# Making the low part of each score chunk on Pool in two instructions of 512 columns

## The chip, the cores and the metric

The kernel runs on one core of one Trainium2 chip. Its time is device microseconds of one execution of the whole program, and the median of three runs is compared. A profile of one further execution shows when each instruction of each engine ran: PE is TensorE's matmuls and PEld its weight loads, DVE is VectorE, ACT is ScalarE, POOL is GpSimd, SP is the engine that issues most transfers.

## The reference

The reference is one layer of a streaming encoder, with 512 tokens of width 1024: norm and modulation, one projection, two kinds of attention merged by gates, and then PEER, which is where the change lies. PEER picks 16 experts for each of 8 heads of every token, out of 16384:

```python
qry = (h @ w_query).reshape(B, S, PEER_HEADS, 2, PEER_HALF)
sc = jnp.einsum('bshpd,hpnd->bshpn', qry, sub_keys)
top_s, top_i = lax.top_k(sc, K)
...
experts = (jnp.take_along_axis(top_i[..., 0, :], i1, axis=-1) * PEER_NKEYS
           + jnp.take_along_axis(top_i[..., 1, :], i2, axis=-1))
g = jax.nn.softmax(best.astype(jnp.float32), axis=-1).astype(h.dtype)
...
u = expert_u[et]
act = jax.nn.gelu(jnp.einsum('td,tkd->tk', xt, u), approximate=False) * gt
return jnp.einsum('tk,tkd->td', act, expert_v[et])
```

## The kernel before

For the first 352 tokens the kernel does not gather experts. It computes the score of every expert with every token: the 16384 rows of `expert_u` come in 128 chunks of 128 experts, each a tile of 128 partitions x 1024 columns. A matrix of gates, zero where an expert was not chosen, then weighs the gelus, and the sum over `expert_v` follows in the same chunks. For the other 160 tokens rows are gathered by indirect DMA, and VectorE makes a dot product of each row.

Products keep the precision of float32 by splitting an operand in a high and a low part and multiplying in three passes. For a score chunk c the steps are:

- SP loads the raw chunk into `ut`, a ring of four buffers (`u_load`, line 494).
- ACT rounds it to the high part `us[:, c % 2, 0]` (`u_high`, L1232), once the scores of chunk c - 2 are done, and in ACT's own order behind the gelu of that chunk (L1241).
- Pool subtracts, raw minus high, and so makes the low part `us[:, c % 2, 1]` (`u_low`, L607). This is the only thing that the change touches. Its semaphore is `u_split`.
- TensorE waits for `u_split` and makes the scores with 24 matmuls (`scores`, L967). It has two banks, and `us` two buffers.

Pool makes the low part of chunks 0 to 36 and 39 to 74, 73 in all; VectorE makes the others (L1649).

The order is written out by hand for each engine. Two stages matter here.

**Ranking stage** (about 405 to 657 us): for each of 8 heads TensorE does the head's query projection (L944), its key scores (L957), and four score chunks. VectorE ranks the key scores of the head (`rank`, lines 1681 to 1740, and `finish`, L1660 to L1672). Pool's order in a head is: low parts of two chunks with the product `index_pick` (L613) behind each, the low part of a query weight (`query_low`, L602, 2048 columns), low parts of two more chunks.

**Hot stage** (about 660 to 889 us, 36 chunks): the gate matrix is built from 96 groups of four tokens. For each group VectorE makes hot_i (L1779) and hot_j; an even group's hot_j has the gate in it (L1787, four instructions), an odd group's is plain (L1782) and ACT multiplies the gate in (`hot_gates`, L1339). Both read `iota`, which lies in PSUM. TensorE then does the group's matmuls (L1011) into one of four banks, and ACT copies them to a stage (L1353), from which SP stores the gates to DRAM. After the scores of each chunk TensorE does 3, 3 or 2 groups, in turn. VectorE stands five groups ahead in its program and has four hot buffers. Beside that it makes the dot products of 48 gathered rows (`dot`, L1655), one or two per chunk, ahead of the chunk's hot instructions. Pool's order per chunk is the low part and then the gathers (`gather`, L624), each of which waits for one of five row buffers.

Behind the hot stage the last piece of the gate matrix is stored, 4 MB in four transfers, while TensorE does nine more chunks of scores; from about 930 us on scores and value products alternate on TensorE, and from about 1300 us the value products stand alone.

Of the kernel before, what the change touches and what calls it, by code (L numbers as in the profile page):

```python
# [16 lines left out]
T = 512  # L17
# [10 lines left out]
RING = 4  # L28
# [36 lines left out]
ALU = mybir.AluOpType  # L65
ACT = mybir.ActivationFunctionType
F32 = mybir.dt.float32
# [90 lines left out]
def dots_beside(s):  # L158

    if s <= E_DOTS:  # L160
        return NE * s // E_DOTS
    return NE + MORE_DOTS * (s - E_DOTS) // (BESIDE - E_DOTS)
# [22 lines left out]
def build(nc, xT, small, consts, pos, w_ada, w_blocks, w_qry, skT, euT, ev, eu, gf_row, out):  # L185
    with ExitStack() as ctx:
# [49 lines left out]
        def carve(*shape, split=None, name=None):  # L236

            n = int(np.prod(shape))
            if split or name:
                a = nc.alloc_sbuf_tensor_at(split or name, [P, n], F32R if split else F32, offset=arena_at + 4 * top[0])[:]  # L240
            else:
                a = arena[:, top[0]:top[0] + n]
            top[0] += n
            assert top[0] <= ARENA, top[0]
            if len(shape) == 2:
                a = a.rearrange("p (a b) -> p a b", a=shape[0])
            if len(shape) == 3:
                a = a.rearrange("p (a b c) -> p a b c", a=shape[0], b=shape[1])
            return a
# [100 lines left out]
        us = carve(2, 2, DC * P, split="u_split")  # L350
# [5 lines left out]
        ut = carve(RING, DC * P, name="u_raw")  # L356
# [32 lines left out]
        def a_buffer(i):  # L389
# [13 lines left out]
        hi_ready, h_split, u_hi, u_split, v_hi, v_split, a_split = map(sem, (  # L403
            "hi_ready", "h_split", "u_hi", "u_split", "v_hi", "v_split", "a_split"))
# [185 lines left out]
        @block.gpsimd  # L590
        def _(pool):
            nc.gpsimd.memset(v_padded[:, 0:HD], 0.0).then_inc(padded, 1)

            def block_low(t):

                pool.wait_ge(w_hi, t + 1)
                nc.gpsimd.tensor_tensor(ws[:, t % 2, 1, :], wraw[:, t % 4, :], ws[:, t % 2, 0, :].bitcast(F32), ALU.subtract).then_inc(w_split, 1)  # L597

            def query_low(n):

                pool.wait_ge(q_hi, n + 1)
                nc.gpsimd.tensor_tensor(q_parts[n % 2][1], q_raw[n % 2], q_parts[n % 2][0].bitcast(F32), ALU.subtract).then_inc(q_split, 1)  # L602

            def u_low(c):

                pool.wait_ge(u_hi, c + 1)
                nc.gpsimd.tensor_tensor(us[:, c % 2, 1, :], ut[:, c % RING, :], us[:, c % 2, 0, :].bitcast(F32), ALU.subtract).then_inc(u_split, 1)  # L607

            def index_pick(n, c):

                pool.wait_ge(picks, n * 2 + (c + 1))
                p4 = pick[:, c, :, :].rearrange("p (t s) k -> p t s k", t=TT)
                nc.gpsimd.tensor_tensor(p4, p4, tif[:, c, :, :].unsqueeze(2).to_broadcast([P, TT, TOPK, TOPK]),  # L613
                                        ALU.mult).then_inc(picked, 1)

            def gather(g):

                if g == 0:
                    pool.wait_ge(turned, 2 * (TT + 1) + 3)
                    pool.wait_ge(idx_ready, 2)  # L620
                if g >= NG:
                    pool.wait_ge(rows_used, g - NG + 1)
                at = idxE[:, g:g + 1] if g < NE else idx[:, (g - NE) % P:(g - NE) % P + 1]
                pool.indirect_dma_start(rows[g % NG], None, eu if g < NE + P else ev_rows,  # L624
                                        bass.IndirectOffsetOnAxis(ap=at, axis=0)).then_inc(rows_in[g % NG], 16)

            for t in range(2, len(BLOCKS)):
                block_low(t)
                if BLOCKS[t] in (("out", 4), ("out", 6)):
                    query_low(BLOCKS[t][1] // 2 - 2)  # L630
            u_low(0)
            nc.gpsimd.memset(gel[:, :, TE:TD], 1.0)
            u_low(1)
            for n in range(HEADS):
                for c in range(2):
                    u_low(PER_HEAD * n + 2 + c)
                    if n:
                        index_pick(n - 1, c)
                if n + 2 < HEADS:
                    query_low(n + 2)  # L640
                u_low(PER_HEAD * n + 4)
                u_low(PER_HEAD * n + 5)
            for c in range(PER_HEAD * HEADS + 2, POOL_U + 1):
                u_low(c)

            for g in range(NG):
                gather(g)
            pool.wait_ge(u_split, EARLY + 2)
            for k in range(BESIDE):
                u_low(EARLY + 2 + k)  # L650
                for g in range(NG + dots_beside(max(0, k - 1)), NG + dots_beside(k)):
                    gather(g)
            for g in range(NG + dots_beside(BESIDE - 1), NE + 2 * P):
                gather(g)
            pool.wait_ge(gf_in, 16)
            pool.wait_ge(z_ready, 2)
            nc.gpsimd.tensor_tensor(z[0], xT2[0], gfb, ALU.mult).then_inc(picked, 1)
            pool.wait_ge(z_ready, 3)
            nc.gpsimd.tensor_tensor(z[1], xT2[1], gfb, ALU.mult).then_inc(picked, 1)
# [1334 lines left out]
```

## Time and profile before

| | |
|---|---|
| runs | 1640.72, 1640.74, 1644.2 us, median 1640.74 |
| profiled execution | 1642.18 us, of which its span is 1640.1 |
| granted TensorE clock, mean | 0.993 |
| PE busy | 1599.0 us, 97% |
| DVE busy | 1351.4 us, 82% |
| ACT busy | 764.3 us, 47% |
| POOL busy | 769.7 us, 47%, 439 instructions |
| POOL L607, the low part | 73 instructions, 176.5 us, mean 2.42 us |
| DVE L1655, the dots | 128 instructions, 159.7 us, mean 1.29 us |

Busy shares are means over stages with different limits. The rows are read by stage: which engine's work is without holes in that stage, and who ends the waits that are left.

### The profile page before, as it was taken

The numbers are of one execution on the slowest core, as the hardware profiler recorded it, in microseconds if no ns is written. First come the engines' busy times: TensorE is split into PE (matmuls) and PEld (weight loads), VectorE is DVE, ScalarE is ACT, GpSimd is POOL, SyncE is SP. The second block draws the span as 40 slices with busy tenths as digits, with TensorE's granted clock in tenths as the row PEclk, the third lists the DMA queues.
The fourth block names the chain that finished last, engine by engine and source line by source line (L and its number), as shares of the span: only waits on it lengthen the run. The fifth ranks groups of instructions, "written<-read, shape, count | busy, mean of one in ns | idle before, by whom it ended". The sixth has DMA issues, their size and how long they took to land.

```text
span 1640.1 us, 24333 instructions
## 1 busy us (share of the span) xinstructions
PE 1599.0 (97%) x8784; PEld 1407.7 (86%) x8784; DVE 1351.4 (82%) x2643; ACT 764.3 (47%) x1316; POOL 769.7 (47%) x439
## 2 busy tenths in 40 slices
PE   6999999999999999999999899999999999999998
PEld 4678787787998999999999899999999888888886
DVE  7457677765888788999998689888879999888887
ACT  3365656544553434666665333333333343333334
POOL 0233333344466665566676356565546543333331
PEclk9999999999999999999999999999999999999999
DMA  8333434341343433688889999999989999999992
GB/s 340 122 129 120 163 116 168 106 142 61 140 141 115 153 117 126 207 326 316 324 339 379 369 402 399 356 344 353 364 320 354 353 400 400 384 371 375 388 360 100
DMA packets 141677, 432.19 MB, mean 264 GB/s; under 512 B 13584, under 2 KB 58640, under 8 KB 135696
## 3 DMA queue, kind: packets, MB, share of 16 engines
q1 hardware_dynamic: 88592, 265.61, 44.0%
q0 software_dynamic: 41472, 151.01, 24.6%
q10 hardware_dynamic: 11520, 14.42, 2.4%
q8 instruction: 46, 0.75, 0.2%
q14 instruction: 47, 0.39, 0.1%
HBM read 389.31 MB, written 41.68 MB: 263 GB/s over the span
## 4 chain that ended last, share of the span: by engine, by line
PE 63%; DVE 28%; issue 4%; DMA 2%; ACT 1%; POOL 1%; SPq 0%; DVEq 0%; ACTq 0%
PE bank L1023 29%; PE bank L722 11%; PE bank L967 11%; PE bank L906 4%; DVE rows L1655 4%; DVE hot_j L1787 3%; DVE hot_i L1779 3%; DVE row_sum L1770 2%; DVE hot_j L1782 2%; DMA u_raw<-euT 1%; DVE slots L1672 1%; DVE arena L1739 1%; DVE arena L1697 1%; DVE arena L1689 1%; PE bank L800 1%
## 5 line engine op out<-in xcount | busy, mean ns | idle before, releaser
L967 PE MATMUL bank<-h_split,u_split 128*128 128x352 f32 x3072 | 518.3, 325 | 8.5 <-DVE u_split L1649 5.3
L967 PEld LDWEIGHTS bank<-h_split,u_split 128*128 128x128 f32 x3072 | 496.4, 189 | 16.7 <-DVE u_split L1649 6.1
L1023 PE MATMUL bank<-v_late,a_late 128*128 128x512 f32 x1440 | 326.7, 389 | 0.0
L1023 PEld LDWEIGHTS bank<-v_late,a_late 128*128 128x128 f32 x1440 | 270.3, 188 | 56.0
L624 POOL DMA_INDIRECT rows<-ev,idx x128 | 166.8, 1303 | 230.3 <-DVE row_sum L1770 201.8
L607 POOL TENSOR_TENSOR u_split<-u_raw,u_split 128x1024 fp32r<-128x1024 f32 x73 | 176.5, 2422 | 172.6 <-ACT u_split L1232 172.5
L624 POOL DMA_INDIRECT rows<-eu,idx x128 | 186.5, 1457 | 146.2 <-DVE dots L1655 122.0
L597 POOL TENSOR_TENSOR block_split<-arena,block_split 128x1024 fp32r<-128x1024 f32 x48 | 121.0, 2521 | 257.1 <-ACT block_split L1087 257.1
L1023 PE MATMUL bank<-v_split,a_split 128*128 128x512 f32 x864 | 204.0, 390 | 0.5 <-DVE a_split L1833 0.5
L1023 PEld LDWEIGHTS bank<-v_split,a_split 128*128 128x128 f32 x864 | 160.9, 188 | 31.2 <-issue 1.2
L1655 DVE CUSTOM_DVE_ANT_0 rows<-rows,h_rows 128x1024 f32<-128x1024 f32 x128 | 159.7, 1285 | 11.0 <-DMA rows<-eu,idx 10.8
L1770 DVE SCALAR_TENSOR_TENSOR row_sum<-rows,agate,row_sum 128x1024 f32<-128x1024 f32 x127 | 162.6, 1280 | 6.4 <-DMA rows<-ev,idx 1.9
L1241 ACT ACTIVATE gelus<-bank 128x352 f32<-128x352 f32 x128 | 59.2, 462 | 230.2 <-PE bank L967 230.0
L1376 ACT ACTIVATE v_late<-v_raw 128x1024 fp32r<-128x1024 f32 x80 | 84.9, 1061 | 163.6 <-PE bank L1023 159.7
L722 PE MATMUL bank<-h_hi_part,block_split 128*128 128x512 f32 x512 | 159.7, 393 | 0.5 <-POOL block_split L597 0.5
L1232 ACT ACTIVATE u_split<-u_raw 128x1024 fp32r<-128x1024 f32 x128 | 134.5, 1052 | 10.7 <-DMA u_raw<-euT 10.6
L1814 DVE TENSOR_TENSOR v_late<-v_raw,v_late 128x1024 fp32r<-128x1024 f32 x80 | 97.8, 1223 | 27.5 <-ACT v_late L1376 25.8
L722 PEld LDWEIGHTS bank<-h_hi_part,block_split 128*128 128x128 f32 x512 | 94.7, 188 | 23.8 <-issue 3.6
L722 PE MATMUL bank<-h_lo_part,block_split 128*128 128x512 f32 x256 | 99.8, 390 | 0.0
L1011 PE MATMUL bank<-hot_i,hot_j 128*128 128x128 f32 x768 | 92.8, 276 | 2.9 <-ACT hot_j L1339 2.9
L1011 PEld LDWEIGHTS bank<-hot_i,hot_j 128*128 128x128 f32 x768 | 90.6, 192 | 3.9 <-ACT hot_j L1339 3.8
L1649 DVE TENSOR_TENSOR u_split<-u_raw,u_split 128x1024 fp32r<-128x1024 f32 x55 | 67.2, 1223 | 29.4 <-ACT u_split L1232 29.2
(279 smaller groups left out, 2367.2 us busy)
## 6 DMA issues: line engine op xcount, KB each, us to landing
u_raw<-euT SPq DMA_DIRECT2D x128, 512.0 KB, 8.5
v_raw<-ev SPq DMA_DIRECT2D x128, 512.0 KB, 7.0
arena<-w_blocks SPq DMA_DIRECT2D x50, 512.0 KB, 3.7
arena<-w_ada SPq DMA_DIRECT2D x12, 2048.0 KB, 8.9
gates_scratch<-stage SPq DMA_DIRECT2D x24, 1024.0 KB, 13.2
gates<-gates_scratch SPq DMA_DIRECT2D x32, 768.0 KB, 10.6
gelu_scratch<-gelus ACTq DMA_DIRECT2D x80, 176.0 KB, 3.9
gelus<-gelu_scratch SPq DMA_DIRECT2D x80, 176.0 KB, 8.7
```

Source lines behind the costliest of these rows:

```text
L597: nc.gpsimd.tensor_tensor(ws[:, t % 2, 1, :], wraw[:, t % 4, :], ws[:, t % 2, 0, :].bitcast(F32), ALU.subtract).then_inc(w_split, 1)
L607: nc.gpsimd.tensor_tensor(us[:, c % 2, 1, :], ut[:, c % RING, :], us[:, c % 2, 0, :].bitcast(F32), ALU.subtract).then_inc(u_split, 1)
L624: pool.indirect_dma_start(rows[g % NG], None, eu if g < NE + P else ev_rows, bass.IndirectOffsetOnAxis(ap=at, axis=0)).then_inc(rows_in[g ...
L722: last = pe.matmul(ps[bank][:], ws[:, t % 2, wp, k * P:(k + 1) * P], h1s[xp][:, k, :], start=(k == 0 and q == 0), stop=(k == DC - 1 and q ...
L967: last = pe.matmul(ps[6 + b][:, 0:TE], us[:, b, wp, k * P:(k + 1) * P], hs[:, xp, k, 0:TE], start=(k == 0 and q == 0), stop=(k == DC - 1 a ...
L1011: last = pe.matmul(ps[2 + b][:, q * P:(q + 1) * P], ohj[:, b, q, :], ohi[:, b, q, :], start=True, stop=True)
L1023: last = pe.matmul(ps[2 * t + f][:], a[:, ap, t * P:(t + 1) * P], v[:, vp, f * 512:(f + 1) * 512], start=(first and q == 0), stop=True, sk ...
L1232: act_(us[:, c % 2, 0, :], ut[:, c % RING, :], ACT.Copy).then_inc(u_hi, 1)
L1376: act_(v_buffer(i)[:, 0, :], vt[:, i % RING, :], ACT.Copy).then_inc(v_hi, 1)
L1655: nv.tensor_tensor_reduce(rows[k % NG], rows[k % NG], of, 1.0, 0.0, ALU.mult, ALU.add, to).then_inc(rows_used, 1)
L1770: nv.scalar_tensor_tensor(acc, rows[g % NG], agate[:, k:k + 1], acc, ALU.mult, ALU.add).then_inc(rows_used, 1)
L1814: nv.tensor_tensor(v_buffer(i)[:, 1, :], vt[:, i % RING, :], v_buffer(i)[:, 0, :].bitcast(F32), ALU.subtract).then_inc(v_split, 1)
```

## The change

Pool's `u_low` makes the low part in two instructions, columns 0 to 511 and then 512 to 1023, instead of one. The wait for the high part stands ahead of the first, the semaphore's increment is on the second. VectorE's own `u_low`, and Pool's other low parts, stay as they are.

```diff
             def u_low(c):
 
                 pool.wait_ge(u_hi, c + 1)
-                nc.gpsimd.tensor_tensor(us[:, c % 2, 1, :], ut[:, c % RING, :], us[:, c % 2, 0, :].bitcast(F32), ALU.subtract).then_inc(u_split, 1)
+                for f in range(2):
+                    at = slice(f * T, (f + 1) * T)
+                    ins = nc.gpsimd.tensor_tensor(us[:, c % 2, 1, at], ut[:, c % RING, at], us[:, c % 2, 0, at].bitcast(F32), ALU.subtract)
+                ins.then_inc(u_split, 1)
```

`T` is 512.

## Rows read from the trace of the kernel before

**Rows 1.** The page: busy tenths of PE in 40 slices; the chain of waits by engine

```profile
PE   6999999999999999999999899999999999999998
...
PE 63%; DVE 28%; issue 4%; DMA 2%; ACT 1%; POOL 1%; SPq 0%; DVEq 0%; ACTq 0%
```

**Rows 2.** Busy time by stretch: stretch, length, each engine's us, clock, DMA share, GB/s

```profile
854.00:873.00 19.00, 17.60 (x129) 17.41 (x128) 19.00 (x37) 12.49 (x31) 13.75 (x8) 1.00 1.01 392
```

**Rows 3.** Instructions in order of time, PEld: start us, us, what

```profile
749.13 3.83 PEld L967 LDWEIGHTS bank<-h_split,u_split 128*128 128x128 f32 x24
752.93 1.91 PEld L1011 LDWEIGHTS bank<-hot_i,hot_j 128*128 128x128 f32 x16
754.76 3.82 PEld L967 LDWEIGHTS bank<-h_split,u_split 128*128 128x128 f32 x24
758.55 2.81 PEld L1011 LDWEIGHTS bank<-hot_i,hot_j 128*128 128x128 f32 x24
761.28 3.82 PEld L967 LDWEIGHTS bank<-h_split,u_split 128*128 128x128 f32 x24
```

**Rows 4.** Waits from 664 to 889 us, PEld and ACT: us, times, longest

```profile
PEld bank L1011 <- ACT hot_j L1339: 3.8, 5, 1.6
...
ACT hot_j L1339 <- DVE hot_j L1782: 43.0, 28, 3.3
```

**Rows 5.** Dots: groups from 411 to 895 us (busy, mean ns); from 930 (min/median/max)

```profile
L1655 DVE CUSTOM_DVE_ANT_0 rows<-rows,cst 128x1024 f32<-128x1024 f32 x32 | 60.0, 1887 | 0.0
...
L1655 DVE CUSTOM_DVE_ANT_0 rows<-rows,h_rows 128x1024 f32<-128x1024 f32 x16 | 27.3, 1735 | 0.0
...
L1655 DVE CUSTOM_DVE_ANT_0 rows<-rows,h_rows x108: 1208/1220/1228, 929.6 to 1205.6; 128x1024 f32<-128x1024 f32 x108
```

**Rows 6.** Instructions in order of time, all engines, around 693 us

```profile
692.43 2.41 POOL L607 TENSOR_TENSOR u_split<-u_raw,u_split 128x1024 fp32r<-128x1024 f32 x1 [3.07 <-ACT u_split L1232]
...
692.73 3.18 DVE L1655 CUSTOM_DVE_ANT_0 rows<-rows,cst 128x1024 f32<-128x1024 f32 x1
...
695.85 1.21 DVE L1655 CUSTOM_DVE_ANT_0 rows<-rows,cst 128x1024 f32<-128x1024 f32 x1
...
698.12 4.09 PE L967 MATMUL bank<-h_split,u_split 128*128 128x352 f32 x24
```

**Rows 7.** Instructions in order of time, DVE and POOL, around 846 us

```profile
845.27 1.22 DVE L1655 CUSTOM_DVE_ANT_0 rows<-rows,h_rows 128x1024 f32<-128x1024 f32 x1
...
845.78 2.97 POOL L607 TENSOR_TENSOR u_split<-u_raw,u_split 128x1024 fp32r<-128x1024 f32 x1 [5.46 <-ACT u_split L1232]
```

**Rows 8.** Durations from 404 to 660 us of two POOL lines, min/median/max ns

```profile
L607 POOL TENSOR_TENSOR u_split<-u_raw,u_split x37: 2377/2399/2822, 412.6 to 649.2; 128x1024 fp32r<-128x1024 f32 x37
...
L602 POOL TENSOR_TENSOR query_lo<-query_raw,query_hi x6: 4616/4624/4631, 434.8 to 577.3; 128x2048 fp32r<-128x2048 f32 x6
```

**Rows 9.** Instructions in order of time, DVE and POOL, around 440 us

```profile
439.34 4.76 POOL L607 TENSOR_TENSOR u_split<-u_raw,u_split 128x1024 fp32r<-128x1024 f32 x2
...
439.51 2.30 DVE L1730 TENSOR_SCALAR arena<-arena 128x64 uint32<-128x64 uint32 x1
```

**Rows 10.** Waits, PEld from 440 to 640 us and DVE from 440 to 660

```profile
PEld bank L967 <- POOL u_split L607: 3.9, 8, 0.9
...
DVE arena L1686 <- issue: 30.6, 7, 5.6
```

**Rows 11.** End of the ranking stage: DVE and PEld in order; busy time by stretch

```profile
641.96 1.54 DVE L1724 CAST arena<-arena 128x128 f32<-128x128 uint32 x1
...
645.14 2.23 DVE L1736 SCALAR_TENSOR_TENSOR arena<-arena 128x64 f32<-128x64 f32 x1
...
650.43 3.79 DVE L1667 TENSOR_TENSOR arena<-arena 128x1024 f32<-128x1024 f32 x2
...
659.20 5.37 PEld L967 LDWEIGHTS bank<-h_split,u_split 128*128 128x128 f32 x24 [1.58 <-DVE u_split L1649]
...
659.50:662.80 3.30, 3.30 (x13) 3.30 (x12) 3.30 (x8) 0.00 (x0) 2.51 (x3) 0.50 0.79 264
```

## The prediction

> **What bounds the kernel now.** I read the chain of waits first, and it misleads: it gives VectorE 28% [rows 1], and in the stretch from 660 to 865 us nearly all of it runs through VectorE. So that stretch was read twice more. The busy time by stretch shows TensorE and VectorE both near full in the same 19 us [rows 2]. The order of weight loads shows what TensorE needs there: for three score chunks and eight groups of hot matmuls the starts lie 3.80, 1.83, 3.79 and 2.73 us apart [rows 3]; a full round of three chunks (3.80 each) and groups of 3, 3 and 2 (2.73, 2.73, 1.83) is 18.7 us with no hole. Twelve rounds fill the stage from 665 to 889 us. The table of waits then says how far TensorE is from that need: its weight loads waited 3.8 us in all, five times, each time for the ACT step that finishes an odd group's hot_j; and ACT itself had waited 43.0 us for VectorE's plain hot_j (L1782) [rows 4]. So TensorE's own work sets the stage, VectorE just keeps up with it, and 3.8 us (about 4.3 with the slower first load after each wait) is all that a faster VectorE can give. From slice 24 of the page to the last but one, some 650 us, TensorE is full [rows 1], so time won or lost before carries through.
>
> **What Pool does to VectorE.** In the hot stage the dot of gathered rows (L1655, two SBUF inputs) lasts 1.21 us when free, yet its mean is 1.89 us over 32 and 1.74 us over 16, with a longest of 3.19; later, with no Pool arithmetic about, 108 of them lie between 1.208 and 1.228 [rows 5]. The excess is 60.0 + 27.3 - 48 x 1.21 = 29 us. One occurrence shows its cause: Pool starts its low part at 692.43, the dot starts 0.30 later and lasts 3.18, so its real work began at 692.73 + 3.18 - 1.21 = 694.70, which is 2.27 after Pool's start and 0.14 before Pool's end [rows 6]. Thirteen dots are like this one, within 0.25 us; eight more arrive late in a Pool instruction and lose 0.1 to 0.9. The offset of 0.30 recurs because ACT, which releases Pool, itself follows VectorE [rows 4]. The hold works the other way too: Pool's 2.97 us instruction had started 0.71 us before the end of a running dot [rows 7]. The hot_i and hot_j instructions read one operand from PSUM and are not held.
>
> The Trainium skill says this outright ("SBUF — State Buffer", section "SBUF: two separate sides"): a VectorE instruction with two SBUF inputs and a GpSimd instruction share one port pair as an exclusive lock, held for the whole instruction, and the loser fully blocks. The trace agrees, with 3.18 us against 1.21.
>
> **The change, part by part.** Removed: 73 Pool instructions of 1024 columns; added: 146 of 512. No wait, DMA or queue moves; the signal comes from the second half, so nobody is released earlier.
>
> (a) Cost of one more Pool instruction. 2048 columns take 4.62 us and 1024 take 2.40 [rows 8]: 2.17 ns a column and 0.18 us fixed, so a half is 1.29 us. Two back to back take 4.76 where two single ones take 4.80 [rows 9], so 0.04 is overlapped. A low part grows by 0.14 us to 2.54. Bounds: 0, if the fixed part is hidden whole, and 0.18, if none of it is. I take 0.14, since both its numbers come from this very operation.
>
> (b) The ranking stage, 435 to 657 us. Here one chunk per head makes TensorE wait for Pool: 3.9 us in eight waits [rows 10]. Each is a chain of gelu, high part, low part behind the scores of two chunks before, so each grows by the 0.14. Six of them lie ahead of the last head's key scores and move everything behind: +0.8 us (0 to 1.1). VectorE's own delays by Pool in these heads cost nothing: it idled 30.6 us in seven waits for scores [rows 10].
>
> (c) The end of that stage, 640 to 660 us. Here VectorE does set the time: the weight loads of chunk 37 waited 1.58 us for a low part made by VectorE [rows 11]. Ahead of it VectorE lost about 1.3 us at L1724, 2.0 at L1736 and 1.4 at the first of two L1667, all under Pool's low parts: they took 1.54, 2.23 and, two together, 3.79, against about 0.2, 0.2 and 1.2 each when free [rows 11]. But VectorE's port users stand close together there (L1724 then L1728; L1736 then two L1739; two L1667), so one half lets the first through and the other half then holds the second. Walking the three low parts through with 1.15 us held per half gives VectorE +0.4 us at the end in one phase and -0.5 in another. TensorE's floor there is not far below either. I take +0.2, bounds -1.5 and +1.5. The loads of chunk 37 also took 5.37 us against the 3.82 of others [rows 3, 11], at a granted clock of 0.50 of full speed (1.2 GHz) for 3.3 us behind TensorE's idle stretches [rows 11]; I leave that as it is.
>
> (d) The hot stage. A dot that arrives 0.30 after Pool's start now waits until 1.15 (1.29 - 0.14), so 0.85 instead of 1.97: 1.12 us saved. Of the thirteen, four are followed at once by another dot, as at 695.85 [rows 6]; there the second half, which queued behind the first dot, holds the second dot, and nothing is won. The late arrivals fall into the second half and lose what they lost. Some nine dots x 1.12 = 10 us are thus freed, most of it before 810 us; even half is more than the 3.8 to 4.3 that TensorE waited, and VectorE may run up to four groups ahead (four hot buffers), so early gains are kept. What is next late is TensorE itself, which can't be shortened. So I take -4.2 us, bounds -4.6 and 0.
>
> The price: where a dot slips between the halves, the low part ends about 1.2 + 0.14 us later. The cover is its lead: the low part of rows 6 ended at 694.84 and its scores start at 698.12 [rows 6], 3.3 us, and no load of the stage waited for a low part [rows 4]. It is shorter where a running dot held the low part, as at 845.78 [rows 7]; one or two such chunks may cost a few tenths, which I put at nothing beside the rest. Without that cover each of the nine would cost up to 1.3 us. Gathers queued behind the low part on Pool go 1.3 us later; five row buffers cover that, as VectorE was busy throughout and so waited for no gather [rows 2].
>
> (e) From 890 to 930 us. The last 4 MB of gates go out when the hot stage ends, and transfers hold TensorE up there. DMA is full already in the 19 us from 854 on, with 1.01 [rows 2], so that batch can start earlier, but may not end earlier by as much. I take 0.6 us lost, bounds 0 and all of (d).
>
> **Sum.** +0.8 (b) +0.2 (c) -4.2 +0.0 (d) +0.6 (e) = -2.6 us. Against the profiled execution (1642.18 us, its span 1640.1) that is 1639.6; that execution is 1.4 us over the median of the three runs shown, 1640.74, and against the median it is 1638.1. I predict 1638.1 us.
>
> **Rivals.** (1) Pool keeps the pair from one half to the next. Then no dot is let in and every low part is just longer: +0.8 (b), +0.4 (c), and in the hot stage 13 held dots x 0.14 = 1.8 us more VectorE work, which is already late: +3.0, 1643.7 us, slower. It decides at every held dot. For it: the second half has nothing to wait for. Against it: two queued low parts ran from 439.34 to 444.10, so their joint lies near 441.72; L1730, held from 439.51, ended at 441.81, 2.3 us ahead of the second one's end [rows 9]. VectorE got in at the joint.
> The Trainium skill has a rule that speaks for this rival ("GPSIMD Engine Reference", section 2.1, "Instruction dispatch"): each Pool core starts the next instruction as soon as its own share of the last is done, so there need be no moment at which all are idle. The rows at 439 us [rows 9] speak the other way; the rule is why the rival keeps a real chance.
> (2) The dots are freed but the end does not move: the batch of DMA behind the hot stage takes the gain, since DMA is full from 854 on [rows 2]. Then only (b) and (c) remain: +1.0, 1641.7 us.
> (3) More is won: the end of the ranking stage falls in the good phase (-1.5) and TensorE's idle time there shrinks so that the low clock does not come (-1.6, the 5.37 against 3.82): with (b), (d) and (e), -5.9, 1634.8 us.
> (4) The two halves have the cost of one and VectorE is let in nowhere: no change, 1640.7 us.
>
> **How the numbers follow.** A measurement of this kernel tells about 0.2% from no change, 3.3 us: below 1637.5 is faster, above 1644.0 slower. The forecast has 0.55; its own range is -5.0 to -0.2 us, 1635.7 to 1640.5, and 0.22 of its 0.55 is faster by that bound. Rival 1 has 0.15 (its own range +1 to +5; 0.08 beyond the bound), rival 2 has 0.14, rival 3 has 0.13, rival 4 has 0.03. So faster 0.22 + 0.13 = 0.35, slower 0.08, the same 0.57. The range leaves out the far part of rivals 1 and 3: 1635.0 to 1642.8.
>
> **What would show it.** Right: the longest dot of the hot stage falls from 3.2 to about 2.1 us and the excess of the 48 dots from 29 to under 20 us; the waits of TensorE for ACT's hot_j fall from 3.8 us to under 1; VectorE shows idle time in the stage; Pool's halves are near 1.29 us, and where a dot slipped in, a second half is near 2.4. The eight waits for Pool in the ranking stage grow from 3.9 to about 5. Wrong: dots still at 3.2 us or more (rival 1); waits for hot_j gone but more waiting between 890 and 930 us (rival 2); halves much over 1.4 us with nothing beside them, which would multiply (b).

## The result

The kernel became slower, by 0.2%: 1645.70 us (median of 11 runs, 1642.70 to 1648.80) against 1642.78 for the kernel before (11 runs beside them), a ratio of 1.002 with the interval 1.0012 to 1.0028, or +2.0 to +4.6 us, +3.3 in the middle. I had predicted 1638.1 us and a range up to 1642.8, counted from a median before of 1640.74; the 11 runs put that median at 1642.78, so 2.0 of the 7.6 us between forecast and result are the base. The profiled execution took 1646.33 us, its span 1644.5. The lines of the changed kernel lie three lines lower: the low part is L609, the scores are L970, the hot matmuls L1014, the dot L1658.

From the page of the kernel after: the first two rows, and two groups (busy, mean ns).

```profile
PE 1599.8 (97%) x8784; PEld 1406.8 (86%) x8784; DVE 1347.5 (82%) x2643; ACT 763.3 (46%) x1316; POOL 797.4 (48%) x512
...
PE 69%; DVE 20%; DMA 4%; issue 4%; POOL 2%; ACT 1%; SPq 0%; DVEq 0%; ACTq 0%
...
L609 POOL TENSOR_TENSOR u_split<-u_raw,u_split 128x512 fp32r<-128x512 f32 x146 | 202.5, 1412 | 151.7 <-ACT u_split L1235 151.5
...
L1658 DVE CUSTOM_DVE_ANT_0 rows<-rows,h_rows 128x1024 f32<-128x1024 f32 x128 | 158.5, 1279 | 9.0 <-DMA rows<-eu,idx 9.0
```

The low part keeps Pool busy for 202.5 us, where it was 176.5. The view of that line by itself shows what is in it (min/median/max ns):

```profile
L609 POOL TENSOR_TENSOR u_split<-u_raw,u_split x146: 1264/1295/2426, 413.7 to 892.8; 128x512 fp32r<-128x512 f32 x146
```

A free half takes 1.295 us, one that finds a dot running up to 2.43. With 146 free halves it would be 189.1 us, so 13.4 us are halves that were held. And yet the dots gained next to nothing: 158.5 us against 159.7.

The waits of the kernel after, PEld from 440 to 640 us, then PEld and DVE from 664 to 891 us (us, times, longest); they answer to [rows 10] and [rows 4].

```profile
PEld bank L970 <- POOL u_split L609: 5.0, 8, 1.0
...
PEld bank L1014 <- ACT hot_j L1342: 5.2, 5, 1.9
...
DVE hot_i L1782 <- PE bank L1014: 0.9, 4, 0.3
```

TensorE waits longer for Pool in the ranking stage (5.0 against 3.9 us), as I had put it. In the hot stage it waits longer for ACT's hot_j too, 5.2 against 3.8, where I had all of these waits vanish. 0.74 of the 5.2 is a wait at 666.60, at the stage's beginning, which same_again (below) has as well; its sum is 4.6, and against that the waits grew by 0.6. The last row is new: VectorE now waits four times for TensorE to give a hot buffer back.

The difference by stage, with that of a second profile of the kernel before (same_again, below), since the stretch ahead of the first low part, which the change can't touch, begins the ranking stage anywhere from 402.1 to 404.5 us in these profiles. Ranking is from the first query projection to the first scores of chunk 37, hot from there to the last hot matmul, behind it from there to the first value product.

| us | before | same_again | after |
|---|---|---|---|
| ranking stage | 255.3 | 255.3 | 256.3 |
| hot stage | 229.9 | 229.2 | 230.1 |
| behind it | 40.7 | 40.2 | 42.0 |

The 229.9 of before holds the stretch at half clock that [rows 11] show, which same_again has not. So the +3.3 us are about +1.0 in the ranking stage, +0.9 in the hot stage, and some 1.5 behind it. The first two are shown below; the third rests on single profiles and is taken up at the end.

### The profile page after: what moved, and what is told of

Its sections match the earlier page's. It is cut to its first block, busy times and chain, and to the rows that moved or that the text cites. A ratio compares the mean times of both kernels' runs of the same rounds, so it can differ in the third digit from the quotient of the medians.

```text
span 1644.5 us, 24406 instructions
## 1 busy us (share of the span) xinstructions
PE 1599.8 (97%) x8784; PEld 1406.8 (86%) x8784; DVE 1347.5 (82%) x2643; ACT 763.3 (46%) x1316; POOL 797.4 (48%) x512
## 4 chain that ended last, share of the span: by engine, by line
PE 69%; DVE 20%; DMA 4%; issue 4%; POOL 2%; ACT 1%; SPq 0%; DVEq 0%; ACTq 0%
PE bank L1026 29%; PE bank L970 14%; PE bank L725 11%; PE bank L909 4%; PE bank L1014 3%; DVE rows L1658 2%; DMA u_raw<-euT 2%; DMA rows<-ev,idx 2%; DVE hot_j L1790 1%; DVE hot_i L1782 1%; DVE arena L1742 1%; DVE slots L1675 1%; DVE row_sum L1773 1%; DVE arena L1700 1%; DVE arena L1692 1%
## 5 line engine op out<-in xcount | busy, mean ns | idle before, releaser
L970 PE MATMUL bank<-h_split,u_split 128*128 128x352 f32 x3072 | 518.7, 325 | 9.7 <-DVE u_split L1652 5.2
L970 PEld LDWEIGHTS bank<-h_split,u_split 128*128 128x128 f32 x3072 | 496.6, 189 | 18.0 <-POOL u_split L609 7.5
L627 POOL DMA_INDIRECT rows<-ev,idx x128 | 168.9, 1320 | 229.3 <-DVE row_sum L1773 200.8
L609 POOL TENSOR_TENSOR u_split<-u_raw,u_split 128x512 fp32r<-128x512 f32 x146 | 202.5, 1412 | 151.7 <-ACT u_split L1235 151.5
L1658 DVE CUSTOM_DVE_ANT_0 rows<-rows,h_rows 128x1024 f32<-128x1024 f32 x128 | 158.5, 1279 | 9.0 <-DMA rows<-eu,idx 9.0
L725 PE MATMUL bank<-h_hi_part,block_split 128*128 128x512 f32 x512 | 159.7, 393 | 0.5 <-POOL block_split L597 0.5
L725 PEld LDWEIGHTS bank<-h_hi_part,block_split 128*128 128x128 f32 x512 | 94.7, 188 | 23.8 <-issue 3.6
L1014 PE MATMUL bank<-hot_i,hot_j 128*128 128x128 f32 x768 | 93.1, 276 | 4.2 <-ACT hot_j L1342 4.2
L1014 PEld LDWEIGHTS bank<-hot_i,hot_j 128*128 128x128 f32 x768 | 90.8, 192 | 5.3 <-ACT hot_j L1342 5.2
```

Of the source, the lines that this page charges most:

```text
L609: ins = nc.gpsimd.tensor_tensor(us[:, c % 2, 1, at], ut[:, c % RING, at], us[:, c % 2, 0, at].bitcast(F32), ALU.subtract)
L725: last = pe.matmul(ps[bank][:], ws[:, t % 2, wp, k * P:(k + 1) * P], h1s[xp][:, k, :], start=(k == 0 and q == 0), stop=(k == DC - 1 and q ...
L970: last = pe.matmul(ps[6 + b][:, 0:TE], us[:, b, wp, k * P:(k + 1) * P], hs[:, xp, k, 0:TE], start=(k == 0 and q == 0), stop=(k == DC - 1 a ...
L1014: last = pe.matmul(ps[2 + b][:, q * P:(q + 1) * P], ohj[:, b, q, :], ohi[:, b, q, :], start=True, stop=True)
L1658: nv.tensor_tensor_reduce(rows[k % NG], rows[k % NG], of, 1.0, 0.0, ALU.mult, ALU.add, to).then_inc(rows_used, 1)
```

## The experiments

The letters are those of the expectations. (A) The loss is the longer low part where TensorE waits for it, in the ranking stage, and the hot stage neither gains nor loses, since a VectorE that is let in earlier runs into the next second half. (B) The loss comes from the hot stage, where a dot that slips between the halves delays the second half. (C) TensorE's holes stem from the few chunks with two dots in a row, and single dots have no hole to close. (D) What is lost behind the hot stage comes from the last low part that Pool makes, chunk 74. Beside these stand the prediction's rivals 1 (Pool keeps the pair of ports between halves) and 2 (the gain is there, but the DMA behind the hot stage takes it).

**One stage alone.** The split in the ranking stage only, the split in the hot stage only, all low parts in four pieces of 256 columns, and the kernel before once more. The diff is that of rank_only; in hot_only the condition is `c > POOL_U`, in four_pieces `pieces` is 4. `POOL_U` is 36.

```diff
-                nc.gpsimd.tensor_tensor(us[:, c % 2, 1, :], ut[:, c % RING, :], us[:, c % 2, 0, :].bitcast(F32), ALU.subtract).then_inc(u_split, 1)
+                pieces = 2 if c <= POOL_U else 1
+                w = D // pieces
+                for f in range(pieces):
+                    at = slice(f * w, (f + 1) * w)
+                    ins = nc.gpsimd.tensor_tensor(us[:, c % 2, 1, at], ut[:, c % RING, at], us[:, c % 2, 0, at].bitcast(F32), ALU.subtract)
+                ins.then_inc(u_split, 1)
```

> Two instructions per low part for chunks 0 to 36 only (ranking stage), one for chunks 39 to 74. Theory A (the loss is the longer low part where TensorE waits for it; the hot stage neither gains nor loses): six waits ahead of the last head, each 0.14 us longer, and up to 1 us at the end of the stage, so +0.8 to +2 us, and the eight waits of the weight loads for Pool's low part from 440 to 640 us grow from 3.9 to about 5. Theory B (the loss comes from the hot stage, where a dot that slips between the halves delays the second half): at most +1 us here, and the 3 us of the change stay away. Either way hot stage as before: longest dot 3.2 us, TensorE waits for ACT's hot_j near 3.8 us.

> Two instructions per low part for chunks 39 to 74 only (hot stage), one for chunks 0 to 36. Theory A: within 1 us of the kernel before; the dots' excess over 1.21 us each stays near 27 to 30 us in sum, since a VectorE that is let in earlier runs into the next second half; waits for hot_j between 3 and 5.5 us. Theory B: +2 to +3 us, with waits for hot_j clearly over 3.8 us. The forecast on record (-4.2 us in this stage) would be -3 us or more, with waits for hot_j under 1 us.

> Four instructions of 256 columns for each of Pool's 73 low parts. Theory A: each low part is 3 x 0.13 = 0.4 us longer than with one instruction, so the six waits ahead of the last head cost about 2.4 us and the end of the stage up to 1 more; in the hot stage a dot waits at most about 0.6 us at each arrival, but may be held again, so its waits for hot_j stay between 2 and 6 us: +2.5 to +5 us in all. If instead shorter holds do let VectorE get ahead: waits for hot_j under 1 us, and the sum near -1 us. Theory B: two or three dots slip into one low part, which ends up to 3 us later, past its lead in some chunks: +5 us or more.

> The kernel before once more, nothing changed, to see how far two profiles of one program differ by stage: 0 us, each theory; stages within 0.5 us of the first profile, except for where the granted clock falls for some microseconds.

| | ratio | interval | ranking | hot | behind | waits for hot_j | excess of 48 dots |
|---|---|---|---|---|---|---|---|
| same_again | 1.0002 | 0.9993 to 1.0011 | 255.3 | 229.2 | 40.2 | 4.6 (6) | 29.3 |
| rank_only | 1.0004 | 0.9994 to 1.0013 | 256.3 | 229.3 | 42.0 | 4.4 (6) | 29.2 |
| hot_only | 1.0014 | 1.0005 to 1.0023 | 255.3 | 230.2 | 42.2 | 5.2 (5) | 27.9 |
| four_pieces | 1.0055 | 1.0042 to 1.0069 | 258.7 | 237.2 | 40.8 | 10.3 (12) | 21.1 |

Times in us; the excess is the time of the 48 dots over 1.21 each. The split costs 1.0 us in the ranking stage and 1.0 in the hot stage, each by itself (0.9 with both). The ranking stage does what the prediction says, head by head. Weight loads in order, before and then after:

```profile
459.68 3.82 PEld L967 LDWEIGHTS bank<-h_split,u_split 128*128 128x128 f32 x24 [0.43 <-POOL u_split L607]
488.17 3.82 PEld L967 LDWEIGHTS bank<-h_split,u_split 128*128 128x128 f32 x24 [0.43 <-POOL u_split L607]
```

```profile
460.70 3.84 PEld L970 LDWEIGHTS bank<-h_split,u_split 128*128 128x128 f32 x24 [0.57 <-POOL u_split L609]
489.35 3.84 PEld L970 LDWEIGHTS bank<-h_split,u_split 128*128 128x128 f32 x24 [0.57 <-POOL u_split L609]
```

The wait grew from 0.43 to 0.57 and with it the period of a head from 28.49 to 28.65 us. At the end of the stage, (c) of the prediction, five steps of VectorE beside the last low parts (L1724, L1728, L1736, two L1739, two L1667) took 1.54, 0.19, 2.23, 2.36 and 3.79 us and now take 0.71, 1.04, 1.35, 3.35 and 3.79: one half lets the first through and the other holds the second, 10.11 us in all before and 10.24 after.

Neither (A) nor (B) fits hot_only whole. Its excess and its waits lie where (A) had them, but (A) had the time within 1 us of before, and the ratio is some 2.3 us (0.8 to 3.8), with 1.0 of it in the stage. (B) has the place right and not the way: no load of the stage waits for a late second half, as all 5.2 us of its waits are for hot_j.

Four pieces free more of the dots (excess 21.1 against 29.3), and yet the hot stage is 8 us longer and TensorE's waits more than twice as long. The waits of four_pieces in that stage, PEld and DVE:

```profile
PEld bank L1016 <- ACT hot_j L1344: 10.3, 12, 2.4
...
DVE hot_i L1784 <- PE bank L1016: 6.4, 7, 1.3
DVE rows L1660 <- DMA rows<-eu,idx: 4.1, 2, 2.1
```

Pool and VectorE of four_pieces, in order:

```profile
765.55 2.82 POOL L611 TENSOR_TENSOR u_split<-u_raw,u_split 128x256 fp32r<-128x256 f32 x4
...
766.48 2.98 DVE L1660 CUSTOM_DVE_ANT_0 rows<-rows,cst 128x1024 f32<-128x1024 f32 x1
```

VectorE loses less to Pool, stands idle 6.4 us for TensorE, and yet TensorE waits more for VectorE. Part of that has another way: VectorE also waited 2.0 and 2.1 us for gathered rows, ahead of its dots at 872.58 and 882.82. The gathers stand behind the low parts in Pool's order; that these made them late is likely and not shown. TensorE's two longest waits, 4.6 of the 10.3 us, come 2.64 us behind hot_i instructions (885.36, 889.57) of the busy stretch that begins at 882.82:

```profile
888.00 1.86 PEld L1016 LDWEIGHTS bank<-hot_i,hot_j 128*128 128x128 f32 x16 [2.28 <-ACT hot_j L1344]
892.21 0.97 PEld L1016 LDWEIGHTS bank<-hot_i,hot_j 128*128 128x128 f32 x8 [2.35 <-ACT hot_j L1344]
```

So four_pieces, which lost 9.0 us where (A) had 2.5 to 5, doesn't tell how much the longer low parts cost in the hot stage by themselves. In the ranking stage they do it plainly: 2.82 us where nothing came between the pieces, waits for Pool from 440 to 640 us of 7.3 against 3.9, and a stage that is 3.4 us longer.

**Is a dot let in between the halves?** This part of the prediction holds, against rival 1. Pool and VectorE of the kernel after, in order:

```profile
712.51 3.53 POOL L609 TENSOR_TENSOR u_split<-u_raw,u_split 128x512 fp32r<-128x512 f32 x2 [3.07 <-ACT u_split L1235]
712.82 2.07 DVE L1658 CUSTOM_DVE_ANT_0 rows<-rows,cst 128x1024 f32<-128x1024 f32 x1
...
853.04 2.54 POOL L609 TENSOR_TENSOR u_split<-u_raw,u_split 128x512 fp32r<-128x512 f32 x2
...
853.16 3.52 DVE L1658 CUSTOM_DVE_ANT_0 rows<-rows,h_rows 128x1024 f32<-128x1024 f32 x1
```

The first dot arrives 0.31 behind Pool, as in [rows 6], and takes 2.07 instead of 3.18: it waited 0.86 us, and the second half waited for it (3.53 in all instead of 2.54). 33 of the 48 dots were held. 20 of them arrived during a second half, with no low part queued behind it, and tell nothing of this. Of the 13 that arrived during a first half, 12 were let in at its end; the second pair of rows shows the exception, which was held for both halves (the same dot was in changed_again, below, at 853.17).

The Trainium skill ("SBUF — State Buffer", "SBUF: two separate sides") has a VectorE instruction with two SBUF inputs and a GpSimd instruction hold their shared ports as an exclusive lock for a whole instruction. The first pair of rows agrees: the dot's own work began at 712.82 + 2.07 - 1.21 = 713.68 us, 1.17 behind Pool's start, about where Pool's first half of 1.295 us ends. The Trainium skill also says ("GPSIMD Engine Reference", section 2.1, "Instruction dispatch") that each Pool core goes on to the next instruction when its own share is done. Twelve of the 13 dots got in at the joint all the same.

**Where the freed time goes.** What the thirteen dots of (d) gained was lost by others. Held for 1.96 to 2.21 us before, twelve of them are held for 0.55 to 1.09 after (the exception for 2.31), 13.3 us less in all. Seventeen dots that Pool had held for 0.11 us at most are now held for 0.25 to 1.10, 13.2 us more. VectorE comes earlier and meets a low part that had been over when it came before; one of the seventeen, before and then after:

```profile
757.93 1.21 DVE L1655 CUSTOM_DVE_ANT_0 rows<-rows,cst 128x1024 f32<-128x1024 f32 x1
```

```profile
758.22 2.27 DVE L1658 CUSTOM_DVE_ANT_0 rows<-rows,cst 128x1024 f32<-128x1024 f32 x1
```

TensorE has four long holes. Its loads behind a wait for ACT's hot_j, three of them before and then after (the first is shown further down):

```profile
804.93 0.97 PEld L1011 LDWEIGHTS bank<-hot_i,hot_j 128*128 128x128 f32 x8 [0.61 <-ACT hot_j L1339]
843.21 0.97 PEld L1011 LDWEIGHTS bank<-hot_i,hot_j 128*128 128x128 f32 x8 [0.88 <-ACT hot_j L1339]
863.69 0.97 PEld L1011 LDWEIGHTS bank<-hot_i,hot_j 128*128 128x128 f32 x8 [1.59 <-ACT hot_j L1339]
```

```profile
806.44 0.97 PEld L1014 LDWEIGHTS bank<-hot_i,hot_j 128*128 128x128 f32 x8 [0.72 <-ACT hot_j L1342]
845.01 0.97 PEld L1014 LDWEIGHTS bank<-hot_i,hot_j 128*128 128x128 f32 x8 [1.14 <-ACT hot_j L1342]
865.77 0.97 PEld L1014 LDWEIGHTS bank<-hot_i,hot_j 128*128 128x128 f32 x8 [1.87 <-ACT hot_j L1342]
```

Each stands behind a chunk with two dots in a row. Not every such chunk has one: there are eleven in the kernel before, and the four with a hole are those whose dots come while TensorE makes the scores of chunk 50, 59, 65 or 68, one place in the round of three chunks; no pair in the other two places has a hole behind it. The first hole, all engines, before and then after:

```profile
741.06 2.38 POOL L607 TENSOR_TENSOR u_split<-u_raw,u_split 128x1024 fp32r<-128x1024 f32 x1 [2.12 <-ACT u_split L1232]
...
742.77 1.75 DVE L1655 CUSTOM_DVE_ANT_0 rows<-rows,cst 128x1024 f32<-128x1024 f32 x1
...
744.45 1.21 DVE L1655 CUSTOM_DVE_ANT_0 rows<-rows,cst 128x1024 f32<-128x1024 f32 x1
...
745.60 0.68 DVE L1779 TENSOR_TENSOR hot_i<-bank,slots_turned 128x512 f32<-128x512 f32 x1
...
748.24 0.97 PEld L1011 LDWEIGHTS bank<-hot_i,hot_j 128*128 128x128 f32 x8 [0.59 <-ACT hot_j L1339]
```

```profile
742.33 3.65 POOL L609 TENSOR_TENSOR u_split<-u_raw,u_split 128x512 fp32r<-128x512 f32 x2 [1.18 <-ACT u_split L1235]
...
743.62 1.22 DVE L1658 CUSTOM_DVE_ANT_0 rows<-rows,cst 128x1024 f32<-128x1024 f32 x1
...
744.76 2.31 DVE L1658 CUSTOM_DVE_ANT_0 rows<-rows,cst 128x1024 f32<-128x1024 f32 x1
...
747.00 0.68 DVE L1782 TENSOR_TENSOR hot_i<-bank,slots_turned 128x512 f32<-128x512 f32 x1
...
749.64 0.97 PEld L1014 LDWEIGHTS bank<-hot_i,hot_j 128*128 128x128 f32 x8 [0.72 <-ACT hot_j L1342]
```

Read it from Pool's start. Before, the low part, the first dot and the second dot follow each other without a gap on the shared ports, and hot_i starts 4.54 us after Pool. After, the first dot isn't held at all (1.22), but it pushes the second half back, and that holds the second dot (2.31). The same work in another order, with one more instruction in it: hot_i starts 4.67 us after Pool. From there to TensorE's load it is 2.64 us in both. So the hole grows by the 0.13 us that the split costs Pool. In the three other places the stretch from Pool's start to hot_i behind the second dot went from 4.56, 4.57 and 4.58 to 4.67, 4.72 and 4.72 (for the fourth, where two chunks with pairs follow each other, it is taken at the first of them). That is the whole growth of the second hole, and half of that of the third and fourth (0.26 and 0.28). There Pool also starts 0.11 and 0.12 us later against TensorE's loads; in both it comes straight from a gather (833.92 for 2.06, low part at 836.00, in the kernel before). Together the four holes grew by 0.78 us.

In the first two places Pool's start in turn is set by TensorE: the gelu waits for the scores, the high part for the gelu, the low part for the high part. Pool starts 1.8 us after TensorE's first hot load of the same chunk (739.22 before, 740.49 after). It is a loop through TensorE, in which a VectorE that is early is held until Pool is done. The next two kernels test whether being early helps, and what closing the holes is worth.

```diff
+                pieces = 2 if c > POOL_U and c % 3 == 1 else 1
```

That is third_only: of each three chunks of the hot stage one is split, and it is not the one ahead of the holes. In small_dots the low part is one instruction, and the first 48 dots cover 8 of the 1024 columns:

```diff
-                nv.tensor_tensor_reduce(rows[k % NG], rows[k % NG], of, 1.0, 0.0, ALU.mult, ALU.add, to).then_inc(rows_used, 1)
+                n = 8 if k < 48 else D
+                nv.tensor_tensor_reduce(rows[k % NG][:, 0:n], rows[k % NG][:, 0:n], of[:, 0:n], 1.0, 0.0, ALU.mult, ALU.add, to).then_inc(rows_used, 1)
```

> Two instructions only for the hot-stage chunks 40, 43, 46 and so on, twelve of the 36, whose low part a dot runs into 0.30 us after it starts; one instruction everywhere else. Theory C (TensorE's holes stem from the few chunks with two dots in a row, where the hold of the second dot passes straight through hot_i, hot_j and ACT to TensorE; the single dots' holds have no hole to close): the dots' excess falls to between 15 and 28 us, but the waits for hot_j stay between 3 and 4.8 us, as in the kernel before, time within 1 us of it. The forecast's own rule (average VectorE time decides): excess down by some 10 us, waits for hot_j under 1.5 us, -2 to -4 us.

> The kernel before, one Pool instruction per low part, with the first 48 dots taken over 8 of 1024 columns: 1.1 us less VectorE work each, which leaves those dot products out of the computation. All theories: VectorE gets ahead, the waits for hot_j fall from near 4 us to under 1. It measures what closing them is worth at the end: -3 to -4 us if the transfers behind the hot stage let it pass, 0 to -1.5 if they take it.

third_only: 1.0006 (0.9997 to 1.0014). Nothing is paid ahead of the holes, dots are freed elsewhere, and the hot stage is 229.2 us, as in same_again, with 4.6 us of waits. The same place in third_only, all engines:

```profile
739.51 0.69 DVE L1784 TENSOR_TENSOR hot_i<-bank,slots_turned 128x512 f32<-128x512 f32 x1 [0.33 <-PE bank L1016]
740.11 2.39 POOL L611 TENSOR_TENSOR u_split<-u_raw,u_split 128x1024 fp32r<-128x1024 f32 x1 [1.31 <-ACT u_split L1237]
...
741.39 2.19 DVE L1660 CUSTOM_DVE_ANT_0 rows<-rows,cst 128x1024 f32<-128x1024 f32 x1
...
743.51 1.22 DVE L1660 CUSTOM_DVE_ANT_0 rows<-rows,cst 128x1024 f32<-128x1024 f32 x1
...
744.66 0.68 DVE L1784 TENSOR_TENSOR hot_i<-bank,slots_turned 128x512 f32<-128x512 f32 x1
...
747.30 0.86 PEld L1016 LDWEIGHTS bank<-hot_i,hot_j 128*128 128x128 f32 x7 [0.60 <-ACT hot_j L1344]
```

VectorE is so early here that it waits 0.33 us for a hot buffer, and its first dot comes 1.28 us after Pool's start, against 1.71 before. It is held 0.98 instead of 0.54; hot_i starts 4.55 us after Pool, and the hole is 0.60. The 0.43 us of lead are gone. The other three holes are 0.61, 0.85 and 1.76 us, against 0.61, 0.87 and 1.62 in same_again: none of the four was shortened by more than 0.02 us.

small_dots: 0.9969 (0.9958 to 0.998), 5.1 us faster. Its hot stage is 225.0 us, 4.2 less than same_again, the stretch behind it 40.6, and the waits for hot_j are 0.7 us. So the ceiling of 4.2 us was right, and closing the holes passes to the end: rival 2 of the prediction is false. VectorE then has the idle time that I had foreseen for the split; its waits in the stage:

```profile
DVE hot_i L1785 <- PE bank L1016: 25.0, 33, 1.6
```

**Taking the second dot away from the first.** If the holes come from two dots in a row, the second one can be made behind the chunk's first hot group. The low part stays in one instruction.

```diff
-                for k in range(dots_beside(s), dots_beside(s + 1)):
-                    dot(k)
+                later = list(range(dots_beside(s), dots_beside(s + 1)))
+                dot(later.pop(0))
...
+                    if later:
+                        dot(later.pop(0))
```

> The kernel before, one Pool instruction per low part, but in a chunk with two dots the second dot stands behind the first hot group instead of ahead of it. Theory C: ACT's hot_j no longer waits for two dots in a row, so the waits for hot_j fall from near 4 to under 2 us, and the time by 1 to 3.5 us. If average VectorE time decides: the dots' excess and the waits stay, within 1 us of before.

1.0004 (0.9995 to 1.0012). The three holes near 748, 805 and 843 us are gone, but the waits fall only from 4.6 to 3.6 us, for the fourth hole has grown from 1.6 to 2.65. PEld of spread_dots:

```profile
861.58 1.78 PEld L1011 LDWEIGHTS bank<-hot_i,hot_j 128*128 128x128 f32 x8 [2.65 <-ACT hot_j L1339]
```

My reading, which no run tests: the three holes had given VectorE time, and without them it comes to the last rounds later, where it has as much work as TensorE, as [rows 2] show. The time is that of before within the interval, and the 1 to 3.5 us that theory C had expected did not come. The loads behind that wait take 1.78 instead of 0.97 us, in a stretch of 3.4 us at a granted clock of 0.50, so this order pays twice. That the three went with the pairs of dots bears theory C out for them; for the fourth it does not hold.

**A split that pays.** In the ranking stage the wait is a chain: gelu, high part, low part. If ACT makes the high part in halves too and Pool follows half by half, the second half of ACT lies beside the first of Pool. The diff shows Pool's side; `u_high` is halved in the same loop, in this stage alone.

```diff
+                pieces = 2 if c <= POOL_U else 1
+                w = D // pieces
+                for f in range(pieces):
+                    pool.wait_ge(u_hi, 2 * c + f + 1 if c <= POOL_U else c + POOL_U + 2)
...
-                ve.wait_ge(u_hi, c + 1)
+                ve.wait_ge(u_hi, c + POOL_U + 2)
```

> In the ranking stage (chunks 0 to 36) ACT makes the high part in two halves as well, and Pool starts each half of the low part behind its half of the high part; the hot stage is as before. Theory A turned round: TensorE's waits there come from the chain gelu, high part, low part; with halves it is about 0.5 us shorter for the first half's share, less 0.14 for Pool's joint and some 0.2 for ACT's: the eight waits from 440 to 640 us fall from 3.9 to between 0.5 and 2.5 us, and the time by 1 to 3 us. If the joints cost as much as the overlap gives: 0.

0.9987 (0.9978 to 0.9996), faster than both kernels. The ranking stage is 253.1 us, 2.2 less, as the waits for Pool from 440 to 640 us are one instead of eight:

```profile
PEld bank L972 <- POOL u_split L611: 1.0, 1, 1.0
```

Together with the spread dots:

> Two edits that each took time out in a stage, together: high and low parts in halves one behind the other in the ranking stage, and the second of two dots behind the first hot group, the hot stage's low parts in one instruction. If they add: -2.0 and -0.5, so -1.5 to -3.5 us, with the ranking stage at 253 us and at most four waits for hot_j.

0.9984 (0.9975 to 0.9993), ranking 253.0 and hot 229.4 us: the gain is that of the halves, and what the spread dots add lies within the interval.

**Behind the hot stage.** Weight loads that waited there, before and then after:

```profile
913.43 3.82 PEld L967 LDWEIGHTS bank<-h_split,u_split 128*128 128x128 f32 x24 [1.29 <-DVE u_split L1649]
920.50 3.84 PEld L967 LDWEIGHTS bank<-h_split,u_split 128*128 128x128 f32 x24 [3.25 <-DVE u_split L1649]
```

```profile
917.48 5.39 PEld L970 LDWEIGHTS bank<-h_split,u_split 128*128 128x128 f32 x24 [3.02 <-DVE u_split L1652]
924.40 3.81 PEld L970 LDWEIGHTS bank<-h_split,u_split 128*128 128x128 f32 x24 [1.53 <-DVE u_split L1652]
```

The long wait comes one chunk earlier, at chunk 79: its scores start 26.3 us behind the last hot matmul, against 24.3 before and 23.3 in same_again. VectorE's low part waits there for ACT, and ACT for the raw chunk, which lands late. Theory D: chunk 74's low part ends later, so SP issues the load of chunk 78 later, and the 4 MB of gates get ahead of the loads. last_only splits chunk 74 alone, all_but_last all but that one, and changed_again is the change once more:

```diff
+                pieces = 2 if c == EARLY + BESIDE + 1 else 1
```

> One Pool low part in two instructions: chunk 74, the last one that Pool makes. Theory D (a dot slips between its halves, it ends about 1.1 us later, SP's load of chunk 78 waits for it, and the loads and gate stores queued behind on SP start later while DMA is full): TensorE starts chunk 79 some 25.5 to 27 us behind the last hot matmul instead of 23 to 24.3, time +1 to +2 us. Rival: that later start is an accident of the transfers: chunk 79 at 23 to 24.5 us, time within 0.5 us of before.

> The change with chunk 74 left in one instruction. Theory D: ranking stage +1.0 us and hot stage +0.9 us as with the whole change, but chunk 79 starts 23 to 24.5 us behind the last hot matmul, so +1.5 to +2.3 us in all. Rival: as the whole change, +2.5 to +3.5 us.

> The changed kernel once more, nothing else altered. All theories: +2.5 to +4 us; the ranking stage 256.3 us and the hot stage 230 us as in its first profile. Theory D: chunk 79 again 26 to 27 us behind the last hot matmul; if that was an accident, 23 to 27.

| | ratio | interval | hot | behind | load of chunk 78 issued | scores of chunk 79 |
|---|---|---|---|---|---|---|
| same_again | 1.0002 | 0.9993 to 1.0011 | 229.2 | 40.2 | 2.9 | 23.3 |
| last_only | 1.0003 | 0.9994 to 1.0012 | 229.3 | 41.1 | 4.0 | 23.8 |
| all_but_last | 1.0018 | 1.0009 to 1.0027 | 230.1 | 41.5 | 3.1 | 25.7 |
| changed_again | 1.0013 | 1.0004 to 1.0022 | 230.1 | 42.2 | 4.0 | 26.4 |

The last two columns are us behind the last hot matmul. The split of chunk 74 does move the issue from 2.9 to 4.0 us, but chunk 79 is not late for it; with all the others split and not this one, it is. So theory D doesn't stand. hot_only (26.6), all_but_last, changed_again and after have the late chunk; four_pieces has 25.1, and the other runs with hardly anything split in the hot stage lie between 23.3 and 25.0. A late chunk 79 thus goes with the split of the hot stage. That it lengthens the stretch is not shown: rank_only and halves_behind needed 42.0 and 41.8 us for it too, with chunk 79 at 24.3 and 24.1; both have 6.8 us at half clock there (rank_only from 920 us on), where after has 3.4. Nor do the times tell: hot_only lost some 2.3 us, 1.0 of it in the hot stage, but its interval reaches from 0.8 to 3.8 us. Whether the split costs anything behind the hot stage, and by what path, is open. The change once more gave 1.0013 to the first time's 1.002; the two intervals overlap.

## Why the prediction was wrong

(a) Right. A half takes 1.295 us where I had 1.29.

(b) and (c) Right: +1.0 us in all for the ranking stage, 256.3 against 255.3; 0.14 us in each head's wait, and 0.13 us more of VectorE's steps at the end.

(d) Wrong, and this is the step that failed: -4.2 us predicted, +0.9 measured. Four things stood in it.
- "Some nine dots x 1.12 = 10 us are thus freed": the nine did gain 1.1 us each, but VectorE was then early for dots that had come clear of Pool before, and those lost as much (13.3 us gained by the thirteen, 13.2 lost by seventeen others). The excess of the 48 fell only from 29.3 (same_again) to 27.9 us, not under 20, and the longest dot was 3.52 us, 2.31 without the exception.
- "Early gains are kept": false, and it decides. I asked whether VectorE may run ahead, and not what the waits of [rows 4] follow. They are five, and [rows 4] give their sum and not their places. Each of the four long ones lies behind two dots in a row and a low part, and where these three fill the shared ports without a gap, they are done at the same time after Pool's start whether VectorE comes early or not. In third_only VectorE came 0.43 us earlier to the first of these places and left it at the same time.
- I took four pairs of dots, those whose first dot comes 0.30 behind Pool as in [rows 6], as the ones where "nothing is won". It is not these that have a hole right behind them. The first three holes follow pairs that arrive 1.45 to 2.18 us after Pool's start, which I had among the late arrivals that "lose what they lost"; the fourth follows a pair (858.76) that isn't held at all, one chunk behind one that is.
- "The price ... which I put at nothing": there it is 0.11 to 0.15 us of the extra instruction in each place where low part and two dots fill the shared ports without a gap, and the holes grew by 0.11 to 0.28 each.

The size of the ceiling was right: with the dots out of the way TensorE's stage is 4.2 us shorter.

(e) Open. I put 0.6 us lost, as the price of a hot stage that ends earlier; it ended later, so that reason was void. The profiles have some 1.5 us more behind the hot stage, and two kernels without any split there have as much.

By terms: +1.0 for (b) and (c) as predicted, 0.9 + 4.2 = 5.1 us off in (d), and about 0.9 in (e) if the one profile is taken at its word: from -2.6 to about +3.3.

Rival 1 named nearly the time (+3.0) for another reason: its Pool keeps the ports from one half to the next, and 12 of the 13 dots that could show it show otherwise. Rival 2 is refuted by small_dots. Rivals 3 and 4 did not occur.

## What to carry to other kernels

Where two engines kept a shared port busy without a gap, the same work was done at nearly the same time in either order (4.54 and 4.67 us here): cutting a piece up helps only where the end of the first piece is what somebody waits for, and otherwise costs its fixed part. Before summing up what a change frees, list the few waits of the bounding engine one by one, with their times, and walk each back to what it follows: time that was freed elsewhere was worth nothing here. Splitting pays where the pieces can follow each other through two engines, as the halves of high and low part did (2.2 us of 2.9 that TensorE waited less).

## What the runs showed that I had not expected

- VectorE holds Pool as well: 13.4 us of the 202.5 that the halves took, with single halves at 2.43 instead of 1.295 us.
- Between two queued Pool instructions VectorE was let in most times, but not every time. With two halves 12 of 13 dots were let in, all but that at 853.16; with four pieces seven of 31 were passed by at one joint or two, as the one at 766.48: its real work began at 766.48 + 2.98 - 1.21 = 768.25 us, 0.12 before the end of Pool's fourth piece at 768.37. What sets this is open.
- The length of a wait of TensorE's does not tell by itself whether its clock falls: 2.65 us were followed by half clock, 1.87 (at 865.77) were not, and the 1.58 of [rows 11] were.
